# Small attention and gate products in 64-wide tiles, and input transposes moved behind the first weight pieces

## The edit

The query-key products use 64 rows of `q_t` and `k_pad` at a time; the even and odd heads of a group now go to different PSUM banks, and the bias addition reads them there. The products with the values are done for 64 output channels at a time, and the gates as 64 x 64 blocks. Pairs 2 to 7 of the transposes of `x` move behind the first three pieces, and the third and fourth attention groups start one key later. Buffers, zero padding and doubling stay as they were.

```diff
--- before.py
+++ after.py
@@ -49,7 +49,7 @@
 
 
 
-SWA_FIRST = (13, 23, 33, 45)
+SWA_FIRST = (13, 23, 34, 46)
 SWA_BIAS, SWA_MAX, SWA_EXP, SWA_NORM, SWA_TR, SWA_TRCOPY, SWA_AV, SWA_OUT = 1, 1, (3, 4, 6), 6, 8, 8, 9, 9
 
 
@@ -748,8 +748,6 @@
             x_pe_pair(pe, 1)
             pe.wait_ge(rel_in, 16)
             nc.tensor.transpose(psum[:, 3, 0:NB], rel_rows[0:NB], ident[0:NB, 0:NB]).then_inc(par_pe, 1)
-            x_pe_pair(pe, 2)
-            x_pe_pair(pe, 3)
             pe.wait_ge(par_done, 1)
 
         def x_act_hi(act, m):
@@ -780,9 +778,11 @@
             split_hi(act, 0, 1 - AHEAD)
             x_act_square(act, 0)
             x_act_square(act, 1)
-            x_act_pair(act, 2)
-            x_act_pair(act, 3)
+            x_act_hi(act, 2)
+            x_act_hi(act, 3)
             split_hi(act, 0, 2 - AHEAD)
+            x_act_square(act, 2)
+            x_act_square(act, 3)
 
         def start_dve(dve):
             dve.memset(rel_rows[0:NB], 0.0).then_inc(rel_zero, 1)
@@ -877,11 +877,13 @@
             if before(LRU_GATES, key):
                 pe.wait_ge(lru_act, 4 * before(LRU_GATES, key))
             for c in range(4):
-                nc.tensor.matmul(psum[:, 4, c * P:(c + 1) * P], q_t[:, g % 2, c // 2, 0:P], k_pad[:, g, c % 2, P:2 * P],
-                                 start=True, stop=True)
+                m, rows = c // 2, slice(64 * (c % 2), 64 * (c % 2) + 64)
+                nc.tensor.matmul(psum[:, (4, 7)[c % 2], m * P:(m + 1) * P], q_t[rows, g % 2, m, 0:P],
+                                 k_pad[rows, g, c % 2, P:2 * P], start=True, stop=True)
             for c in range(4):
-                ins = nc.tensor.matmul(psum[:, 5 + c // 2, (c % 2) * S:(c % 2 + 1) * S], q_t[:, g % 2, c // 2, P:2 * P],
-                                       k_pad[:, g, c % 2, :], start=True, stop=True)
+                m, rows = c // 2, slice(64 * (c % 2), 64 * (c % 2) + 64)
+                ins = nc.tensor.matmul(psum[:, 5 + c % 2, m * S:(m + 1) * S], q_t[rows, g % 2, m, P:2 * P],
+                                       k_pad[rows, g, c % 2, :], start=True, stop=True)
             ins.then_inc(swa_qk, 1)
 
         SHAPES = ((4, P), (2, S), (2, S))
@@ -895,12 +897,16 @@
             if g:
                 dve.wait_ge(swa_tr, g)
             b = bias[:, g % 2]
-            for n, src in enumerate((b[:, :, 0:P], b[:, 0:2, :], b[:, 2:4, :])):
-                dve.tensor_tensor(part(lg[:, n], n), part(psum[:, 4 + n], n), src, ALU.add).then_inc(swa_lg, 1)
+            dve.tensor_tensor(lg[:, 0].rearrange("p (m e s) -> p e m s", m=2, e=2),
+                              psum[:, 4:8:3, 0:S].rearrange("p e (m s) -> p e m s", m=2),
+                              b[:, :, 0:P].rearrange("p (m e) s -> p e m s", m=2), ALU.add).then_inc(swa_lg, 1)
+            for e in range(2):
+                dve.tensor_tensor(lg[:, 1:3, e * S:(e + 1) * S], psum[:, 5 + e].rearrange("p (m s) -> p m s", m=2),
+                                  b[:, e::2, :], ALU.add).then_inc(swa_lg, 1)
 
         def swa_max_dve(dve, g):
             for n, (c0, c1) in enumerate(((0, 4), (4, 6), (6, 8))):
-                dve.wait_ge(swa_lg, 3 * g + n + 1)
+                dve.wait_ge(swa_lg, 3 * g + (3 if n else 1))
                 ins = dve.tensor_reduce(smx[:, 0, c0:c1], part(lg[:, n], n), AX_X, ALU.max)
                 if n < 2:
                     ins.then_inc(dve_seq, 1)
@@ -969,9 +975,12 @@
 
         def swa_av_pe(pe, g):
             pe.wait_ge(swa_pt, 3 * (g + 1))
-            nc.tensor.matmul(psum[:, 6], vdup[:, 1, g], prob_t[:, 0], start=True, stop=True)
-            nc.tensor.matmul(psum[:, 7], vdup[:, 0, g], prob_t[:, 1], start=True, stop=False)
-            nc.tensor.matmul(psum[:, 7], vdup[:, 1, g], prob_t[:, 2], start=False, stop=True).then_inc(swa_av, 1)
+            for bank, tb, n, first, last in ((6, 1, 0, True, True), (7, 0, 1, True, False), (7, 1, 2, False, True)):
+                for e in range(2):
+                    d = slice(64 * e, 64 * e + 64)
+                    ins = nc.tensor.matmul(psum[d, bank].rearrange("p (m e q) -> p e m q", m=2, e=2)[:, e], vdup[:, tb, g, d],
+                                           prob_t[:, n].rearrange("p (m e q) -> p e m q", m=2, e=2)[:, e], start=first, stop=last)
+            ins.then_inc(swa_av, 1)
 
         def swa_views(g, half):
 
@@ -1023,11 +1032,13 @@
             pe.wait_ge(swa_pt, 3 * before([k + SWA_TRCOPY for k in SWA_FIRST], key))
             if m:
                 pe.wait_ge(lru_act, 4 * m)
-            for t in range(2):
+            for e in range(2):
                 for n in range(2):
-                    ins = nc.tensor.matmul(psum[:, 4 + t, n * S:(n + 1) * S], gate_w[:, n, 2 * m + t], xc[:, m % 2, t],
-                                           start=True, stop=True)
-                ins.then_inc(lru_gate, 1)
+                    for t in range(2):
+                        d = slice(64 * (e ^ t), 64 * (e ^ t) + 64)
+                        ins = nc.tensor.matmul(psum[d, 4 + t, n * S:(n + 1) * S], gate_w[d, n, 2 * m + t, d], xc[d, m % 2, t],
+                                               start=True, stop=True)
+            ins.then_inc(lru_gate, 2)
 
 
 
@@ -1093,7 +1104,7 @@
                 dve.tensor_tensor(ff_op[:, n, S:2 * S], gl[:, t], ff_op[:, n, 0:S].bitcast(F32),
                                   ALU.subtract).then_inc(ff_ready, 1)
 
-        for m, k in ((4, 0), (5, 0), (6, 1), (7, 1)):
+        for m, k in ((2, 0), (3, 0), (4, 1), (5, 1), (6, 2), (7, 2)):
             at_key("pe", k, x_pe_pair, m)
         for m in range(4, 8):
             at_key("act", m - 4, x_act_pair, m)
```

## The computation

```python
def even_mixer(hn, w_in, ...):
    proj = hn @ w_in                  # 2048 -> q 1024 | k 256 | v 256 | xb 1024 | gb 1024
    # q: 16 heads of 64; k, v: 4 heads of 64, each shared by a group of 4 query heads
    y_a = swa_sink_attention(q, k, v, sinks, rel_bias)
    y_b = rg_lru_branch(xb, gb, ...)
    return jnp.concatenate([y_a, y_b], axis=-1) @ w_out

# swa_sink_attention: blocks of 128 queries, each sees its own 128 keys and the 128 before
logits = einsum('bnqhgd,bnshd->bnhgqs', qb, kb) * 64 ** -0.5   # d = 64
logits = where(valid, logits + bias, -inf)
m = maximum(max(logits), sink); p = exp(logits - m)
w = p / (sum(p) + exp(sink - m))
out = einsum('bnhgqs,bnshd->bnqhgd', w, vb)

# rg_lru_branch: the gates are 16 blocks of 64 x 64
r = sigmoid(einsum('bshi,hij->bshj', xh, gate_a_w) + gate_a_b)
i = sigmoid(einsum('bshi,hij->bshj', xh, gate_x_w) + gate_x_b)
```

## The kernel as it stood

| | |
|---|---|
| time, median of 3 | 2117.89 us |
| profiled execution | 2118.83 us, span 2117.1 us |
| TensorE matmul (PE) busy | 2100.8 us, 99% |
| weight load (PEld) busy | 1788.2 us, 84% |
| VectorE (DVE) busy | 1233.2 us, 58% |
| ScalarE (ACT) busy | 1077.7 us, 51% |
| chain that ended last | PE 99% |

### Profiler output for the unedited kernel

How to read it: one execution, slowest core, us unless ns; L and a number is a source line. 1 busy time by engine, 2 the same in 40 slices (tenths; PEclk the granted TensorE clock), 3 DMA queues, 4 the chain that set the end, 5 groups by cost and what they waited for, 6 DMA issues and landing times.

```text
span 2117.1 us, 30055 instructions
## 1 busy us (share of the span) xinstructions
PE 2100.8 (99%) x10823; PEld 1788.2 (84%) x10823; DVE 1233.2 (58%) x1567; ACT 1077.7 (51%) x1575; POOL 41.0 (2%) x80
## 2 busy tenths in 40 slices
PE   8999999999999999999999999999999999999998
PEld 7888888888888888888888888888888888888886
DVE  6688656556655655655545544566556645655654
ACT  6578555435534544554444555455435534534554
POOL 3010000000000000000000000000000000000000
PEclk9999999999999999999999999999999999999999
DMA  8544655665666566656666544556666666566654
GB/s 261 157 143 145 202 180 189 192 196 182 195 193 192 183 197 189 189 191 187 189 190 189 181 137 130 192 183 190 190 193 189 191 194 183 185 204 191 190 190 148
DMA packets 297679, 390.97 MB, mean 185 GB/s; under 512 B 12240, under 2 KB 205424, under 8 KB 297456
## 3 DMA queue, kind: packets, MB, share of 16 engines
q1 hardware_dynamic: 296512, 385.98, 58.2%
q0 software_dynamic: 944, 3.70, 0.6%
q10 hardware_dynamic: 128, 0.03, 0.0%
HBM read 387.53 MB, written 2.12 MB: 184 GB/s over the span
## 4 chain that ended last, share of the span: by engine, by line
PE 99%; ACT 0%; DMA 0%; POOL 0%; issue 0%; SPq 0%; DVE 0%; ACTq 0%; DVEq 0%; POOLq 0%
PE psum L394 49%; PE psum L419 15%; PE psum L421 15%; PE psum L420 15%; PE psum L453 1%; PE psum L1178 0%; PE psum L1204 0%; PE psum L883 0%; DMA h<-in_x_dram 0%; PE psum L1220 0%; PE psum L1028 0%; PE psum L880 0%; PE psum L579 0%; PE psum L577 0%; PE psum L578 0%; PE psum L1206 0%
## 5 line engine op out<-in xcount | busy, mean ns | idle before, releaser
L373 DVE TENSOR_TENSOR w_split<-raw,w_split 128x1024 fp32r<-128x1024 f32 x728 | 885.0, 1226 | 753.2 <-ACT w_split L366 752.6
L366 ACT ACTIVATE w_split<-raw 128x1024 fp32r<-128x1024 f32 x728 | 764.4, 1058 | 822.1 <-PE psum L421 486.2
L394 PE MATMUL psum<-hg_op,w_split 128*128 128x512 f32 (+1 forms) x6016 | 1063.1, 338 | 0.0
L394 PEld LDWEIGHTS psum<-hg_op,w_split 128*128 128x128 f32 x6016 | 917.7, 189 | 134.4 <-issue 1.4
L419 PE MATMUL psum<-w_split,ff_op 128*128 128x512 f32 x1264 | 493.0, 390 | 0.0
L421 PE MATMUL psum<-w_split,ff_op 128*128 128x512 f32 x1264 | 491.8, 389 | 0.0
L420 PE MATMUL psum<-w_split,ff_op 128*128 128x512 f32 x1264 | 491.8, 389 | 0.0
L421 PEld LDWEIGHTS psum<-w_split,ff_op 128*128 128x128 f32 x1264 | 237.3, 188 | 49.7
L420 PEld LDWEIGHTS psum<-w_split,ff_op 128*128 128x128 f32 x1264 | 237.3, 188 | 49.1
L419 PEld LDWEIGHTS psum<-w_split,ff_op 128*128 128x128 f32 x1264 | 237.3, 188 | 47.9
L434 ACT ACTIVATE cross<-psum 128x256 f32<-128x256 f32 x188 | 65.9, 377 | 58.6 <-PE psum L394 58.3
(11 more groups left out here) (160 smaller groups left out, 645.6 us busy)
## 6 DMA issues: line engine op xcount, KB each, us to landing
raw<-in_w_up_dram SPq DMA_DIRECT2D x256, 512.0 KB, 3.8
raw<-in_w_down_dram SPq DMA_DIRECT2D x256, 512.0 KB, 4.3
raw<-in_odd_w_in_dram SPq DMA_DIRECT2D x96, 512.0 KB, 3.8
raw<-in_even_w_in_dram SPq DMA_DIRECT2D x56, 512.0 KB, 4.0
raw<-in_even_w_out_dram SPq DMA_DIRECT2D x32, 512.0 KB, 4.0
raw<-in_odd_w_out_dram SPq DMA_DIRECT2D x32, 512.0 KB, 3.7
mix<-rel_dram POOLq DMA_DIRECT2D x4, 512.0 KB, 5.7
out_dram<-mix SPq DMA_DIRECT2D x4, 512.0 KB, 2.7
```

What stands on the lines that cost most here:

```text
L366: act.activation(w_hi[:, slot], raw[:, rs], ACT.Copy).then_inc(hi_done, 1)
L373: dve.tensor_tensor(w_lo[:, slot], raw[:, rs], w_hi[:, slot].bitcast(F32), ALU.subtract).then_inc(lo_done, 1)
L394: ins = nc.tensor.matmul(o, l, r, start=(k == 0 and n == 0), stop=(k == KT - 1 and n == 1), skip_group_check=True)
```

## A guess before measuring

The prediction took TensorE, busy 99% of the span, to bound the kernel. Products and wait saved, shape changes paid: -8.7 - 0.8 + 2.4, about -7 us, so 2111 us, range 2106 to 2120.

## On the chip

About level: a run takes 0.25% more time than it did.

The changed kernel took 2124.08 us (median of 10 runs, 2121.95 to 2124.95) beside 2118.31 us for the kernel before: a ratio of 1.0025, 95% interval 1.0017 to 1.0034. It is slower, above the forecast range. The profiled execution took 2121.95 us, the shortest of the ten, with a span of 2120.1 us, so the trace shows somewhat less than the usual loss.

A forecast was written before the change was run, and what follows sets the result against it.

The forecast's parts named there:

- the later third group loses its wait of 0.83 us: Even mixer, third attention group started one key later: TensorE's wait of 0.83 us goes, entered as -0.8 us.
- ScalarE and VectorE have room: ScalarE and VectorE, busy 26.75 and 26.52 of 30 us, leave some room; no size given.
- The strongest way to the slow side: Halves do not overlap, gates take 1.8 us more four times, with shape changes about 2126 us; slower in all 0.22.
- 8.7 us saved by the products: Attention groups: if halves run at once, 256-column query-key records and value products halve, (0.9 + 1.28) x 4 = 8.7 us.
- 24 changes of tile shape: Even mixer: each change priced like one 128-column record, about 0.1 us, 2.4 us lost in all.
- the narrow query-key records: Eight 128-column records per attention group, about 0.9 us: no saving counted, as weight loads may set their pace.
- The gates, counted as even: Gate stages, about 1.8 us each: twice as many instructions of the same 256 columns, so in pairs they only break even.
- The same work later: Kernel start: eight transposes, 1.6 us ahead of the first weight piece, moved behind it; worth nothing on balance.

## Looking back

### Why the prediction was wrong

**The main cause.** The time was lost by the one place by which the third and fourth attention groups were moved. It sends the third group's last exponentials behind the second gate stage's tanh, decay and square root on ScalarE, and its reciprocal behind that stage's scan on VectorE; TensorE then stands 5.46 us before the transposes of the probabilities. With the attention where the change had put it and that one gate stage moved behind the exponentials, the wait was gone and the kernel took 2115.89 us, 8.2 us less than the full change. With the attention's old places it took 2114.67 us, 9.4 us less; the new places alone, on the kernel before, cost 8.6 us (2127.11 us) and made the same wait of 5.46 us. The change as a whole took 2124.08 us, 2118.31 us before.

**The step that failed.** The forecast took the later place for a gain: "the later third group loses its wait of 0.83 us". It looked at the beginning of the moved group alone and put its end at nothing. The 0.83 us did go, 5.46 us came at the other end, and the term entered as -0.8 us was measured at +8.6 to +9.4 us. That ScalarE and VectorE have room, busy 26.75 and 26.52 of 30 us, was counted in favour; but a share of busy time says nothing of the order in which an engine takes its work. What decided could be read before the result: the last exponentials stand six keys behind a group's start, the gate stage's tanh stood at key 39, and 33 + 6 is 39, 34 + 6 is 40. At an equal key the attention is taken first, so at 39 its exponentials stood ahead of the tanh, and at 40 behind it. The strongest way to the slow side was put down to halves that do not overlap; they do.

**The products: right in kind, the size in part by luck.** The forecast had 8.7 us saved by the products and 2.4 us paid for 24 changes of tile shape, 6.3 us. With the 64-wide products alone the kernel took 2112.03 us against 2118.46 us, 6.4 us less. Both terms were too small. In the trace 64-row and 64-column records start in pairs 7 ns apart, and a pair of 256 columns takes the 216 ns that one full record took; the narrow query-key records, for which nothing was counted, pair as well (112 ns, as one full record). That alone would save 0.45 us and 0.86 us in the narrow and wide query-key products and 1.28 us in the products with the values: 2.6 us a group, 10.4 us in all. But around such products time is lost. The gates, counted as even, are even in their pairs, and yet a gate stage took 1.87 us for 1.54 us: 0.33 us for going into the small shape and out of it, where two changes were priced at 0.2 us. At that rate 24 changes cost about 4 us, and 10.4 less 4 is 6.4 us (an estimate from these starts). In the same way a group's query-key products with the change back to the large matrix took 1.51 us for 2.43 us. The Trainium skill, TensorEngine Tiling (Array Packing), Key Properties, has tiles work in parallel and a change of mode drain the engine: the first agrees with the pairs; the second would fit the 0.33 us, but no run shows what the engine does in that time.

**The start: counted as nothing, cost 2.6 to 3.0 us by the medians.** "The same work later" was wrong in that it left out what waits for that work. With all else as in the changed kernel, putting the transposes back gave 2121.12 us for 2124.08 us; with the old attention places 2112.03 us for 2114.67 us. The first piece does start earlier with the transposes out of its way, but from its end to a transpose 25 us later (that of the gate parameters) TensorE needs 26.97 to 27.85 us in the four traces with moved transposes and 25.03 to 25.06 us in the four without: 0.8 us are the transposes themselves, and waits of 0.49 us and up to 0.88 us for the later squares and norm are added. In these traces TensorE is 1.9 us behind there on average; the rest of the 2.6 to 3.0 us is not shown. The transposes are slow at the very start, 1.97 us for eight against 1.03 us later, and the first piece takes anything from 3.90 to 5.15 us; that this is the lower clock is likely, not shown, because the granted clock is given as 1.00 for the first 20 us.

**ScalarE and VectorE had room.** As forecast, as long as the order of their work stays: with the products alone the waits in the even mixer were 0.49 us and 0.49 us, 0.83 us and 0.47 us before, though the third group's transposes came 5.3 us earlier.

**Do the parts add up?** Products -6.4 us, start +2.6 us, later places +9.4 us make +5.6 us, but they must, since each is taken from the kernel before it. What tests it is the other order: the later places cost 8.6 us on the kernel before, 9.1 us with the products alone, 9.4 us with the moved transposes as well, and the start 2.6 us with the old places and 3.0 us with the new ones. Within the intervals, of about 2 us to either side, these runs do not show the parts to depend on each other.

**Left open.** The fourth group's share: waits of 2.12 us and 0.58 us. It is small beside the third's: with the second gate stage moved, where these waits stay, the kernel took 1.2 us more than with the old places (2115.89 us for 2114.67 us). With the third gate stage moved behind the fourth group's maxima the first wait went and the second grew to 3.99 us, and the kernel took 2126.27 us. The trace puts the group's last exponentials behind the sigmoids of the fourth gate stage and the gelu of the second gate output; no run moved these alone. Nor did a run part ScalarE's order from VectorE's at the third group.

### What to carry to other kernels

Before work is moved by one place in a hand-made order, list for every engine what its parts come to stand behind, the last part above all: here a wait of 0.83 us at the head of a group was traded for 5.46 us at its end. Work that fills a wait at the start is not gained by moving it: it is still to be done, and what waits for it comes later, here by 1.9 us. When a change has several parts, time each alone: here a gain of 6.4 us lay under losses of 2.6 us and 9.4 us.

### What the runs showed of the hardware

Float32 products on halves of the array overlap: in the changed kernel the records of 64 rows, of 64 columns and of 64 x 64 start two at a time, 7 ns apart, and the next two 216 ns later with 256 streamed columns, as one full record did before. With the change of shape eight records of 64 rows and 128 columns took 0.54 us for 0.89 us with 128 rows. Blocks of 64 x 64 in the two diagonal quarters, twice as many records, therefore gain nothing in pairs, and were slower than full ones by 0.33 us in 1.54 us.

TensorE came back slow from the long waits and not from the short one. After the wait of 5.46 us four transposes took 1.12 us, 0.60 to 0.66 us otherwise. From the first transpose to the value products it took 5.62 us in the changed kernel, with a granted clock of 0.92 from 160 to 170 us, 7.03 us in the kernel with the third gate stage moved, with 0.72 there, and 4.25 us in the kernel without that wait, with 1.00. That stretch was at the lower of the two levels, 1.2 GHz, for part of its time. After the wait of 3.99 us at the fourth group, in the kernel with the third gate stage moved, the same stretch took 5.82 us, 4.36 us in the changed kernel. After the wait of 2.12 us the 64 products took 11.43 us, with no wait ahead of them 11.42 us. So the stall of 5.46 us cost 1.4 to 2.8 us beyond its length in these two kernels. Between executions of one kernel it seems to differ, too: nine of the ten of the changed kernel had a mean granted clock of 0.996 or 0.997 and took 2123.15 us or more, the profiled one 0.999 and 2121.95 us.

GpSimd and VectorE slowed each other: in the changed kernel GpSimd's two scalings took 3.47 us, 2.49 us before, where VectorE was idle for most of that time, while the two weight splits on VectorE beside them took 4.04 us, 2.35 us elsewhere in that kernel. The Trainium skill, SBUF — State Buffer, SBUF: two separate sides, has one of the two hold a shared port pair for its whole instruction when VectorE reads two operands from SBUF, as the split does; these numbers agree.
